# A hybrid decoder layer on eight cores: GpSimd's instructions in pieces, weight conversions held longer, out's residuals on VectorE, and u's gelu written with tanh

### What is the reference?

```
xn = RMSNorm(x)
u, v, q, k, va, ga, gb = split(xn @ w_in)
u, v = gelu(u), gelu(v)                      # the tanh form
a = u * (tril(W_s[g]) @ RMSNorm(v) + b[g])
b = sliding_window_attention(q, k, va)       # 16 heads, window 128, sinks, ALiBi
h = sigmoid(ga) * (a @ w_oa) + sigmoid(gb) * (b @ w_ob)
x = x + h @ w_out
x = x + relu(RMSNorm(x) @ w_up)^2 @ w_down
y = RMSNorm(x)
```

### Which lines change?

There are five parts. Large instructions of GpSimd become several small ones. The count in `held` grows by one conversion a chunk, where it grew by two, from the first chunk of up on. The residual x enters the first three pairs of out by an addition on VectorE, where TensorE had added it as a matmul with the identity; the fourth pair keeps the matmul. The squares of the second norm are folded to one tile by GpSimd before TensorE sums them, where TensorE had summed four tiles. The gelu of u, one instruction of ScalarE, becomes u cubed (GpSimd, by pair), u + 0.044715 u^3 (VectorE), tanh (ScalarE) and (1 + tanh) times u times the mixing values (GpSimd and VectorE); the factor one half goes into the scale of the conversion of a.

```diff
 def held(by, c):
-    return base + (last - FIRST_OUT) // 3 + 2 * (c - last)
+    return base + (last - FIRST_OUT) // 3 + (c - last)
...
+        bend = place("bend", [P, KT, TT], F32, r_sq)
...
 # ScalarE
+                if p == FIRST["ga"] + 4:
+                    act.wait_ge(a_ready, 1)
+                    copy(a_cat[:, :, 0, :], u[:, :, :], GATE_SCALE).then_inc(a_hi, 1)
...
                 if p == FIRST["ga"]:
-                    act.wait_ge(added, FIRST["ga"])
-                    nc.scalar.activation(u[:, :, :], u[:, :, :], ACT.Gelu_apprx_tanh).then_inc(u_gelu, 1)
-                if p == FIRST["ga"] + 2:
-                    act.wait_ge(a_ready, 1)
-                    copy(a_cat[:, :, 0, :], u[:, :, :], X_SCALE).then_inc(a_hi, 1)
+                    act.wait_ge(bend_ready, 1)
+                    nc.scalar.activation(bend[:, :, :], bend[:, :, :], ACT.Tanh, scale=math.sqrt(2 / math.pi)).then_inc(u_gelu, 1)
...
 # VectorE, in add(p)
+                if stage == "out" and p + 1 < FIRST["up"]:
+                    chain.link(last)
+                    last = tt(dest(p), dest(p), x[:, tiles(p), :], ALU.add)
                 last.then_inc(added, 1)
...
 # VectorE, in second_half(p)
-                if p == FIRST["ga"] + 3:
+                if p == FIRST["ga"] - 1:
+                    dve.wait_ge(cubed, D // CW)
+                    stt(out=bend[:, :, :], in0=bend[:, :, :], scalar=0.044715, in1=u[:, :, :], op0=ALU.mult, op1=ALU.add).then_inc(bend_ready, 1)
+                if p == FIRST["ga"] + 2:
+                    dve.wait_ge(u_gelu, 1)
+                    dve.wait_ge(u_mixed, 1)
+                    stt(out=u[:, :, :], in0=bend[:, :, :], scalar=1.0, in1=u[:, :, :], op0=ALU.add, op1=ALU.mult).then_inc(a_ready, 1)
+                if p == FIRST["ga"] + 4:
                     dve.wait_ge(a_hi, 1)
-                    rest_of(a_cat[:, :, 1, :], u[:, :, :], a_cat[:, :, 0, :]).then_inc(a_split, 1)
+                    stt(out=a_cat[:, :, 1, :], in0=u[:, :, :], scalar=GATE_SCALE, in1=a_cat[:, :, 0, :].bitcast(F32),
+                        op0=ALU.mult, op1=ALU.subtract).then_inc(a_split, 1)
...
 # GpSimd: xp_g and mix_w in four pieces, the same way as u here
             def slope_biases(g):
-                last = two(alibi[:, g * HPG:(g + 1) * HPG, :], dist[:, :].unsqueeze(1).to_broadcast([P, HPG, 2 * P]),
-                           slopes[:, g * HPG:(g + 1) * HPG].unsqueeze(2).to_broadcast([P, HPG, 2 * P]), ALU.mult)
+                for h in range(g * HPG, (g + 1) * HPG):
+                    last = two(alibi[:, h, :], dist[:, :], slopes[:, h:h + 1].to_broadcast([P, 2 * P]), ALU.mult)
...
+                if stage == "u":
+                    wait_added(pool, p)
+                    if j == 0:
+                        pool.wait_ge(mixed, 1)
+                    chain.link(two(bend[:, tiles(p), :], u[:, tiles(p), :], u[:, tiles(p), :], ALU.mult))
+                    two(bend[:, tiles(p), :], bend[:, tiles(p), :], u[:, tiles(p), :], ALU.mult).then_inc(cubed, 1)
                 if p == FIRST["ga"] + 1:
                     pool.wait_ge(mix_s_ready, 1)
-                    pool.wait_ge(u_gelu, 1)
-                    two(u[:, :, :], u[:, :, :], mix[:, :, :], ALU.mult).then_inc(a_ready, 1)
+                    pool.wait_ge(bend_ready, 1)
+                    for n in range(KT // 2):
+                        ks = slice(2 * n, 2 * n + 2)
+                        last = two(u[:, ks, :], u[:, ks, :], mix[:, ks, :], ALU.mult)
+                    last.then_inc(u_mixed, 1)
                 if stage == "oa":
                     if j == 0:
                         pool.wait_ge(ga_ready, 1)
-                        chain.link(nc.gpsimd.tensor_scalar(ga[:, :, :], ga[:, :, :], 1.0, None, ALU.add))
+                    chain.link(nc.gpsimd.tensor_scalar(ga[:, tiles(p), :], ga[:, tiles(p), :], 1.0, None, ALU.add))
...
+                if p == FIRST["up"]:
+                    pool.wait_ge(squared[2], D // CW)
+                    chain.link(two(sq_2[:, 0:2, :], sq_2[:, 0:2, :], sq_2[:, KT - 2:KT, :], ALU.add))
+                    two(sq_2[:, 0, :], sq_2[:, 0, :], sq_2[:, 1, :], ALU.add).then_inc(sq_ready[2], 1)
...
 # TensorE
                 if p == NORM_2[0]:
                     pe.wait_ge(sq_ready[2], 1)
-                    pe.wait_ge(squared[2], D // CW)
-                    sums(2, sq_2, B_STAT, (0, 1, KT - 2, KT - 1), KT - 1)
+                    sums(2, sq_2, B_STAT, (0,), 0)
...
-                if STAGE_OF[p] == "out" and half == 0:
+                if p == FIRST["up"] - 1 and half == 0:
                     for j in range(2):
                         mm(ps[:, slot(p) + j, 0:TT], ident[:, :], x[:, 2 * (p - FIRST["out"]) + j, :], start=False, stop=False)
```

More of the change, by code:

```diff
@@ L17 @@
 from contextlib import ExitStack
+import math
 import numpy as np
@@ L357, in build_step @@
         pad_zero = sem("pad_zero")
+        cubed, bend_ready, u_mixed = sem("cubed"), sem("bend_ready"), sem("u_mixed")
         ga_ready, gb_ready, h_a_ready, h_ready, h_hi, h_split = (sem(n) for n in (
@@ L960, in _ @@
             pool.wait_ge(x_split, KT // 2)
-            two(xp_g[:, :, :], xp[:, :, :], gain_s[:, G1, :].unsqueeze(2).to_broadcast([P, KT, P]), ALU.mult).then_inc(xp_gained, 1)
+            for n in range(KT // 2):
+                ks = slice(2 * n, 2 * n + 2)
+                last = two(xp_g[:, ks, :], xp[:, ks, :], gain_s[:, G1, ks].unsqueeze(2).to_broadcast([P, 2, P]), ALU.mult)
+            last.then_inc(xp_gained, 1)
             def distances():
@@ L994, in gather_squares @@
                     step = two(s_[:, 0:2, :], s_[:, 0:2, :], s_[:, 2 * j:2 * j + 2, :], ALU.add)
-                    if j < D // CW - 2:
+                    if j < D // CW - 2 or n == 2:
                         chain.link(step)
@@ L1009, in first_half @@
                     pool.wait_ge(mix_w_in, 16)
-                    nc.gpsimd.affine_select(out=mix_w[:, :, :], in_=mix_w[:, :, :], compare_op=ALU.is_ge, fill=0.0,
-                                            base=0, pattern=[[0, KT], [1, P]], channel_multiplier=-1).then_inc(mix_w_ready, 1)
+                    for n in range(KT // 2):
+                        ks = slice(2 * n, 2 * n + 2)
+                        last = nc.gpsimd.affine_select(out=mix_w[:, ks, :], in_=mix_w[:, ks, :], compare_op=ALU.is_ge, fill=0.0,
+                                                       base=0, pattern=[[0, 2], [1, P]], channel_multiplier=-1)
+                    last.then_inc(mix_w_ready, 1)
                 if p == NORM_2[0]:
```

### What does the profiler show before the change?

One profiled execution on the slowest core, in us unless ns is written; L12 is line 12 of the kernel. 1 busy time (PEld: TensorE's weight loads), 2 busy tenths in 40 slices (PEclk: granted clock), 3 DMA queues, 4 the chain that ended last, 5 costly groups with the idle time before them and its releaser, 6 DMA issues.

```text
span 272.0 us, 6244 instructions; the slowest of 8 cores (268.0 to 272.0 us)
## 1 busy us (share of the span) xinstructions
PE 246.9 (91%) x2434; PEld 231.5 (85%) x2434; DVE 227.1 (83%) x348; ACT 199.6 (73%) x325; POOL 70.0 (26%) x82
## 2 busy tenths in 40 slices
PE   0578999899999989999999998899999999999972
PEld 0567999799897878888999998899999899999961
DVE  1379969979998999898998568489999999989932
ACT  4379567785999999968763688178998978777710
POOL 3320063082003600073300020202742222038131
PEclk9999999999999999979999999599999999999995
DMA  6999999999988867899999987879879999999402
GB/s 174 266 359 270 297 316 275 322 341 316 297 264 275 263 189 220 281 289 292 254 320 336 344 294 184 259 264 260 288 208 291 298 320 304 282 334 337 185 0 78
DMA packets 21389, 73.07 MB, mean 269 GB/s; under 512 B 3024, under 2 KB 3408, under 8 KB 21360
## 3 DMA queue, kind: packets, MB, share of 16 engines
q1 hardware_dynamic: 21216, 72.66, 85.7%
q10 hardware_dynamic: 144, 0.02, 0.0%
HBM read 71.86 MB, written 1.06 MB: 268 GB/s over the span
## 4 chain that ended last, share of the span: by engine, by line
PE 53%; DVE 17%; ACT 12%; DMA 7%; issue 6%; POOL 3%; DVEq 0%; POOLq 0%; ACTq 0%
PE ps L1296 31%; PE ps L1303 14%; DVE w_lo L643 9%; DMA raw<-weights 5%; ACT w_hi L441 5%; PE ps L1072 2%; DMA gain<-gains 2%; ACT prob L487 1%; ACT low_sums L441 1%; PE ps L1146 1%; ACT prob L441 1%; ACT x_g L441 1%; POOL rstd L955 1%; PE ps L1065 1%; PE ps L1164 1%
## 5 line engine op out<-in xcount | busy, mean ns | idle before, releaser
L643 DVE SCALAR_TENSOR_TENSOR w_lo<-raw,w_hi 128x1024 f16<-128x1024 f32 x126 | 158.7, 1280 | 1.2 <-PE ps L1228 0.7
L441 ACT ACTIVATE w_hi<-raw 128x1024 fp32r<-128x1024 f32 x123 | 128.0, 1051 | 37.4 <-DMA raw<-weights 23.3
L1296 PE MATMUL ps<-x_cat,w_hi 128*128 128x260 f32 x560 | 87.8, 301 | 6.3 <-DVE tmp L713 2.1
L1296 PEld LDWEIGHTS ps<-x_cat,w_hi 128*128 128x128 f32 x560 | 74.5, 196 | 8.9 <-issue 2.8
L1303 PE MATMUL ps<-x,w_lo 128*128 128x130 f16 x560 | 45.7, 225 | 0.0
L1296 PE MATMUL ps<-r_cat,w_hi 128*128 128x260 f32 x256 | 38.5, 293 | 0.1
L1303 PEld LDWEIGHTS ps<-x,w_lo 128*128 128x128 f16 x560 | 33.2, 100 | 3.5
L1296 PEld LDWEIGHTS ps<-r_cat,w_hi 128*128 128x128 f32 x256 | 32.5, 188 | 0.3 <-DVE tmp L721 0.3
L985 POOL TENSOR_TENSOR r_cat<-relu,r_cat 128x260 fp32r<-128x260 f32 x16 | 17.4, 1097 | 37.8 <-ACT r_cat L441 37.7
L441 ACT ACTIVATE low_sums<-ps 128x260 f32<-128x260 f32 x51 | 19.1, 374 | 10.0 <-PE ps L1303 10.0
L1303 PE MATMUL ps<-r,w_lo 128*128 128x130 f16 x256 | 20.2, 221 | 0.0
(11 more groups left out here) (187 smaller groups left out, 325.6 us busy)
## 6 DMA issues: line engine op xcount, KB each, us to landing
raw<-weights SPq DMA_DIRECT2D x126, 512.0 KB, 6.7
whole<-weights SPq DMA_DIRECT2D x6, 512.0 KB, 11.8
x<-x_own SPq DMA_DIRECT2D x2, 260.0 KB, 4.6
y_out<-y SPq DMA_DIRECT2D x2, 260.0 KB, 2.1
xp<-x_prev SPq DMA_DIRECT2D x1, 512.0 KB, 12.0
mix_w<-sgu_t SPq DMA_DIRECT2D x1, 512.0 KB, 9.0
mix_b<-sgu_b SPq DMA_DIRECT2D x1, 512.0 KB, 12.2
kv_out<-kv SPq DMA_DIRECT2D x1, 260.0 KB, 6.6
```

What stands on the lines that cost most here:

```text
L441: return nc.scalar.activation(dst, src, ACT.Copy, scale=scale)
L643: stt(out=w_lo[:, m % RING], in0=raw[:, m % RAW], scalar=W_SCALE, in1=w_hi[:, m % RING].bitcast(F32), op0=ALU.mult, op1=ALU.subtract).then ...
L1296: mm(ps[:, slot(p) + j, 0:2 * TT], w_hi[:, ring, i, j * P:(j + 1) * P], x_[:, k, :, :].rearrange("p a t -> p (a t)"), start=(k == 0), stop ...
```

### How long did it take before?

| what | value |
|---|---|
| time, median of 3 runs | 275.34 us (275.0 to 275.81) |
| the profiled execution: its own time | 273.73 us |
| its span, slowest core (core 7) | 272.0 us |
| spans of the eight cores | 268.0 to 272.0 us |
| PE busy | 246.9 us, 91% |
| PE weight loads busy | 231.5 us, 85% |
| VectorE busy | 227.1 us, 83% |
| ScalarE busy | 199.6 us, 73% |
| GpSimd busy | 70.0 us, 26% |
| DMA | 73.07 MB, mean 269 GB/s |

### What was expected?

TensorE was taken to bound the kernel, standing still only where an addition freeing a PSUM slot comes late. The terms 5.3 + 0.9 - 1 = 5.2 us gave 270.1 us, range 267.3 to 275.0 us.

### Faster or slower?

New time over old: 1.016, so slower.

The changed kernel takes 279.97 us (median of 4 runs, 278.88 to 280.96) against 275.57 us (275.0 to 276.94) of the kernel before: ratio 1.016, 95% interval 1.0121 to 1.020. It is 4.4 us slower where 5.2 us faster were forecast. The profiled execution took 280.96 us, its slowest core's span is 279.2 us, PE is busy for 253.6 us (91%), VectorE for 231.3, ScalarE for 197.6 and GpSimd for 89.4 us.

A forecast was written before the change was run, and what follows sets the result against it.

The forecast's parts named there:

- I count nothing there: In u and ga: ScalarE loses two 1.28 us table loads, VectorE gets two 1.24 us instructions and GpSimd waits; counted zero.
- The rival I named: TensorE stands for out's later operand at low clock, VectorE's GpSimd wait stalls ga: about 277 us; slower by over 0.3%: 0.12.
- The other half of that sentence: At out: TensorE, freed earlier, stands still for out's later operand, so the clock falls there instead; no separate size.
- 5.3 us for the whole pairs of up: After up's whole pairs: an earlier VectorE copy removes TensorE's 2.1 us wait and 3.2 us lost at half clock.
- The folded sums: Second norm's sums: folding the squares saves TensorE about 0.9 us, by the profile's 240 ns each.
- The 1 us set against out's later operand: From out's sums to the second norm's operand: three 0.43 us additions stand in the chain; 1 us counted as loss.
- The 1.3 us wait for ga's addition: In u and ga: ScalarE's loss of two 1.28 us table loads may end this wait; nothing counted.

### Why was the prediction wrong?

The main cause is the gelu of u written out with tanh. With it alone put back to one instruction the kernel took 275.42 us, against 280.66 us with it on the same chip: 5.2 us, and the stretch of u and ga, from the first product of the attention's probabilities (`p_t`) to the first product of a, shortened by 5.0 us (32.9 to 27.9 us). On cores 0 to 3 alone the difference is 6.2 us (273.8 and 267.6 us).

**The step that failed: "I count nothing there" for u and ga.** I set two table loads of 1.28 us on ScalarE against two instructions of about 1.24 us on VectorE and called it even, on the premise that TensorE stands still only where an addition that frees a PSUM slot comes late. The premise left out a wait that the trace of the kernel before shows, 0.4 us, and the two engines do not trade one for one. VectorE takes its instructions in order, and between u's last addition and ga's second pair stands a small reduction of the sampled token's scores (0.33 us), for which TensorE waits before it may score the third group of heads. The new polynomial was put ahead of it. The reduction came 3.7 us later (9.24 us after u's last addition, 5.54 before): 1.34 us in which VectorE waits for GpSimd's last product, about 1.6 us for the polynomial, and most of the rest in two conversions slowed beside GpSimd. TensorE then stood 4.7 us, on each of the eight cores, and returned at half clock (0.50) for 4 to 6 us in the first trace.

That this wait is for the reduction stands in the code and is shown by the way it follows it: TensorE goes on 0.1 us after the reduction's end on every core of every trace. With the reduction 6.4, 9.2 and 13.2 us after u's addition (the gelu's new steps moved two pairs later in their queues, the changed kernel, GpSimd's instructions made whole again) TensorE waited 1.8, 4.7 and 8.6 us: 4.5 to 4.6 us less each time. At 5.5 us it waited 0.2 to 0.5 us, under the 1.0 us of this line, as TensorE itself came to the place some 0.6 us later there.

**The rival I named had this in it, at too small a price.** I wrote that VectorE's wait for GpSimd might stall ga, with 277 us. The wait came, but what it stalled was the reduction of the sampled token's scores. The other half of that sentence, a low clock for out's later operand, did not happen: TensorE waited at most 0.9 us for it in any trace of a variant.

**5.3 us for the whole pairs of up: the mechanism was right, the size was not.** The forecast took away a wait of TensorE for VectorE's copy of the first whole pair and the half clock after it. The copy is on time in every kernel with the held conversions, and no half clock follows. But with these, the residuals and the folded squares as the only changes the kernel took 274.83 us, 2.1 us under the kernel before (276.96 us), where the sum of these parts was 5.2 us. Two things made the term too large.

It was read on one core of a trace at full clock: the half clock after the wait lasted 6.8 us on that core, 3.4 us on six others and was missing on one. From the first product of out to the first of down the kernel before took a median of 69.6 us over the cores of that trace. The changed kernel with the gelu's steps two pairs later in their queues differs from it, from out on, by these three parts; two of its cores kept full clock there and took 65.5 and 65.9 us: some 3.8 us gained, not 5.2.

And the wait depends on the clock. A second trace of the kernel before, with 0.81 over the whole pairs, has no such wait on four cores and 0.7 to 1.2 us on the others; the slower TensorE comes later to the copy. On those four cores the same stretch took 69.3 to 70.8 us, and with the gelu's steps later, on the same chip and with about as much of it at 0.81, 66.9 to 68.7 us, core by core 1.6 to 2.4 us less. So the gain of 2.1 us fits a chip that grants 0.81 there. How it divides among the three parts wasn't tried; where there was no wait to save it came from something else.

**The smaller terms.** The folded sums run in 0.43 us instead of 1.22, close to the 0.9 us forecast, though not by the 240 ns a record that I gave for it: twelve records at that price would be 2.9 us, and all sixteen took 1.22 us together, overlapping. The 1 us set against out's later operand did not show: from out's first product to the whole pairs' first took 12.4 to 13.9 us in the traces with the additions on VectorE and 13.7 to 14.4 us in the kernel before. The 1.3 us wait for ga's addition did end, but not by the table loads: with the gelu put back and GpSimd in pieces it is gone too, and with GpSimd's instructions whole again as well it is back at 1.3 us on all eight cores. It goes with GpSimd's long instructions in VectorE's way: in the first trace a VectorE copy that takes 0.17 us elsewhere took 1.86 us there and ended at 92.77 us, as GpSimd's alibi product of 2.87 us did (92.74). But nothing was gained by its end: in pieces, with the old gelu, TensorE waits 0.7 us for ScalarE's copy of the probabilities and 1.0 us at the next transposes instead, and the stretch of u and ga stays at 27.9 us.

**The pieces, which the prediction did not price.** GpSimd's large instructions had been cut into small ones. With the new gelu, whole instructions in their place cost 3.5 us more (284.12 us, against 280.66); with the old gelu they make no clear difference (275.42 us in pieces, 274.83 us whole, ranges overlapping). A GpSimd instruction in VectorE's way holds it up to its own end: a conversion that takes 1.21 us alone took 3.28 us beside a whole product of 2.69 us, and ended 1.1 us after it. The Trainium skill, "SBUF — State Buffer", section "Who interferes with whom", says that VectorE and GpSimd share a port pair under an exclusive lock held for a whole instruction; the three such cases in the trace with whole instructions agree, each ending 1.1 us after GpSimd's end. In pieces VectorE waits less and GpSimd more: the product xp_g took 5.3 to 8.9 us in four pieces, and whole 1.9 us on all but three cores, where it took 6.5 us.

### What carries over to other kernels?

Before work is moved to an engine that takes its instructions in order, look at what stands behind the new instruction in its queue and who waits for that; the instruction's own time was the lesser part of its price here (1.6 us of a delay of 3.7). A saving on one engine pays for work on another only if the path runs through the first. And a wait read from one trace is worth what it costs at the clock of that trace: where TensorE is granted less, a wait for another engine can already have closed.

### What did the runs show of the hardware?

The granted clock has a value besides 1.0 and 0.5: 0.81, held in stretches of some 3 to 33 us, with full clock between them and TensorE busy throughout. In the changed kernel's first trace the profiled core has it from about 44 to 52, 140 to 154, 171 to 178 and 194 to 227 us. The Trainium skill, "TensorE: Matmul & The Clock Gate", section "Seeing it yourself", tells of a peak-current limit that takes a whole die to 13/16 of the clock; 0.81 agrees with that figure, but here it goes by pairs of cores (0 and 1, 2 and 3, and so on) and not by the die: with the gelu's steps two pairs later in their queues cores 0 and 1 had it for 15.1 us and cores 2 and 3 not at all. It was absent on all eight cores in one trace of the kernel before and present on all eight in another, so a difference between two traces can be the clock's alone, and a kernel has to be compared with its neighbour on the same chip.
